# Operands of two channel pairs built ahead of the last gate slots, and output weights split inside the first scan steps

## The diff under test

`ends(0)` and `ends(1)` go ahead of the split of the fourth last gate slot on VectorE. The four splits of `p_ya` (one ScalarE copy and one VectorE subtraction each) leave the handover: one is done at the end of each of the scan steps 0 to 3, on ScalarE after the step's last state copy, on VectorE after `masked_gh(m + 1)`. TensorE waits for bank pair 0 ahead of `alpha_beta(0)` and for bank pair 1 behind it. The order of the group norms is as it was.

```diff
@@ ScalarE
             gate_out(p_gate.turns - 1, 1)
-            ahead(p_ya)
...
                     nc.scalar.activation(sv[0:C, m % 2, c + 1, :], ps[0:C, 2, 0:2 * C], ACT.Copy).then_inc(s_ready, 1)
+                if m < RING:
+                    ahead(p_ya, [m])
@@ VectorE
             for k in range(slots):
+                if k == slots - RING:
+                    ends(0)
+                    ends(1)
                 if k >= RING:
                     split_lo(p_gate)(p_gate.n0 + k, 0, k // p_gate.slots, k % p_gate.slots)
...
-            ahead(p_ya)
             for g in range(ZG):
                 dve.wait_ge(zs_in[g], 32)
             V.memset(sv[0:C, 0, 0, :], 0.0)
             V.memset(sv[0:C, 1, 0, :], 0.0).then_inc(sv_zero, 1)
...
             for m in range(2):
-                ends(m)
                 masked_ab(m)
...
                 if m + 1 < NM:
                     masked_gh(m + 1)
+                if m < RING:
+                    ahead(p_ya, [m])
@@ TensorE
             pe.wait_ge(z12_ready, ZG)
-            for b in range(2):
+            def gates_out(b):
                 pe.wait_ge(pair_free[b], (p_gate.q0 + 8 - b + 1) // 2)
...
+            gates_out(0)
             for c in range(NC_):
                 alpha_beta(0, c)
+            gates_out(1)
             w_products(0)
             values_t(0)
```

More of the change, by code:

```diff
@@ L1216, in ends @@
                                 pend[:, m, :].unsqueeze(2).broadcast_to((P, NC_, C)), ALU.mult).then_inc(dd_ready, 1)
+            slots = p_gate.chunks * p_gate.slots
+            for k in range(slots):
+                if k == slots - RING:
+                    ends(0)
+                    ends(1)
+                if k >= RING:
+                    split_lo(p_gate)(p_gate.n0 + k, 0, k // p_gate.slots, k % p_gate.slots)
+                for s in range(steps_by(k), steps_by(k + 1)):
+                    step(s)
+            for g in range(ZG):
+                dve.wait_ge(zs_in[g], 32)
+            V.memset(sv[0:C, 0, 0, :], 0.0)
+            V.memset(sv[0:C, 1, 0, :], 0.0).then_inc(sv_zero, 1)
             def gn_center(b):
```

## The program it belongs to

```python
proj = u @ w_in[i]
rw_seg, q, k, v, gate_a, gate_b = jnp.split(proj, col_split, axis=-1)
y_a = rwkv7_branch(...)            # ends in the scan below, then a group norm per head
y_b = diff_attention_branch(...)
merged = sigmoid(gate_a) * (y_a @ w_branch_a[i]) + sigmoid(gate_b) * (y_b @ w_branch_b[i])

def step(S, inp):                  # per head (16) and direction (2), over 256 tokens
    r_t, w_t, k_t, v_t, kk_t, a_t = inp
    sa = -jnp.einsum('dbhij,dbhj->dbhi', S, kk_t)
    S = (S * w_t[..., None, :] + sa[..., :, None] * (kk_t * a_t)[..., None, :]
         + v_t[..., :, None] * k_t[..., None, :])
    return S, jnp.einsum('dbhij,dbhj->dbhi', S, r_t)
```

## The kernel as it stood

| | |
|---|---|
| median of 3 runs | 2475.97 us (2475.59 to 2476.27) |
| profiled execution, its own time | 2474.4 us |
| its span | 2472.6 us |
| busy: PE, DVE, ACT, POOL | 2367.8 (96%), 1353.1 (55%), 1067.9 (43%), 140.7 us (6%) |
| chain that ended last | PE 90%, DVE 5%, DMA 2%, ACT 1% |
| granted PE clock, 1283 to 1291 us (last gate slots) | 1.00 |
| granted PE clock, 1291.5 to 1299.5 us (handover) | 0.80 |
| granted PE clock, 1299.5 to 1308 us (first inner products) | 0.78 |
| granted PE clock, 1308 to 1435 us (scans) | 1.00 |
| DMA rate, 1291.5 to 1299.5 us and 1308 to 1343 us | 184 and 25 GB/s |

### One profiled run, no edit

One profiled execution on the slowest core, in us unless ns is written; L12 is line 12 of the kernel. 1 busy time (PEld: TensorE's weight loads), 2 busy tenths in 40 slices (PEclk: granted clock), 3 DMA queues, 4 the chain that ended last, 5 costly groups with the idle time before them and its releaser, 6 DMA issues.

```text
span 2472.6 us, 32643 instructions
## 1 busy us (share of the span) xinstructions
PE 2367.8 (96%) x12491; PEld 1938.4 (78%) x12491; DVE 1353.1 (55%) x1615; ACT 1067.9 (43%) x1417; POOL 140.7 (6%) x201
## 2 busy tenths in 40 slices
PE   8999999999998999999989976798999999999997
PEld 6888888888887777777777755687888888888886
DVE  4455444444556557988434565565555444444455
ACT  5444433444445645544442224344544443444442
POOL 1000000000001002220101130000000000000000
PEclk9999999999999999999999987899999999999999
DMA  7666666666556565667961032375666656666654
GB/s 249 188 188 192 188 191 193 192 190 187 190 188 214 174 176 165 198 204 239 281 186 55 21 101 85 121 243 164 196 188 193 187 189 194 192 192 187 191 191 136
DMA packets 227793, 444.89 MB, mean 180 GB/s; under 512 B 23132, under 2 KB 25456, under 8 KB 226272
## 3 DMA queue, kind: packets, MB, share of 16 engines
q1 hardware_dynamic: 207872, 399.82, 53.3%
q0 software_dynamic: 9696, 38.69, 4.8%
q10 hardware_dynamic: 10112, 4.83, 0.7%
HBM read 423.88 MB, written 19.40 MB: 179 GB/s over the span
## 4 chain that ended last, share of the span: by engine, by line
PE 90%; DVE 5%; DMA 2%; ACT 1%; issue 1%; POOL 0%; ACTq 0%; DVEq 0%; SPq 0%; POOLq 0%
PE ps L1464 27%; PE ps L1466 26%; PE ps L1465 26%; DVE wlo L913 1%; DMA raw<-in_w_in 1%; PE ps L1699 1%; PE ps L1511 1%; PE ps L1740 1%; PE ps L1725 1%; PE ps L1715 1%; PE ps L1700 1%; PE ps L1741 1%; PE ps L1756 1%; PE ps L1760 0%; PE ps L1489 0%
## 5 line engine op out<-in xcount | busy, mean ns | idle before, releaser
L913 DVE TENSOR_TENSOR wlo<-raw,whi 128x1024 fp32r<-128x1024 f32 (+1 forms) x760 | 929.2, 1228 | 927.2 <-ACT whi L486 925.4
L486 ACT ACTIVATE whi<-raw 128x1024 fp32r<-128x1024 f32 (+1 forms) x760 | 800.6, 1058 | 1008.2 <-PE ps L1466 946.1
L1464 PE MATMUL ps<-whi,uhi 128*128 128x512 f32 (+1 forms) x2272 | 900.5, 396 | 11.4 <-DVE ulo L1236 6.0
L1465 PE MATMUL ps<-wlo,uhi 128*128 128x512 f32 (+1 forms) x2272 | 887.9, 391 | 0.0
L1466 PE MATMUL ps<-whi,ulo 128*128 128x512 f32 (+1 forms) x2272 | 887.6, 391 | 0.0
L1464 PEld LDWEIGHTS ps<-whi,uhi 128*128 128x128 f32 x2272 | 429.9, 189 | 110.8 <-issue 12.0
L1466 PEld LDWEIGHTS ps<-whi,ulo 128*128 128x128 f32 x2272 | 429.2, 189 | 89.5
L1465 PEld LDWEIGHTS ps<-wlo,uhi 128*128 128x128 f32 x2272 | 429.9, 189 | 84.8
L1464 PE MATMUL ps<-whi,hthi 128*128 128x512 f32 x704 | 274.2, 389 | 0.0
L1466 PE MATMUL ps<-whi,htlo 128*128 128x512 f32 x704 | 273.9, 389 | 0.0
L1465 PE MATMUL ps<-wlo,hthi 128*128 128x512 f32 x704 | 273.9, 389 | 0.0
(11 more groups left out here) (268 smaller groups left out, 1501.4 us busy)
## 6 DMA issues: line engine op xcount, KB each, us to landing
raw<-in_ffn_w_gu SPq DMA_DIRECT2D x352, 512.0 KB, 3.6
raw<-in_ffn_w_down SPq DMA_DIRECT2D x176, 512.0 KB, 4.3
raw<-in_w_in SPq DMA_DIRECT2D x160, 512.0 KB, 4.1
raw<-in_w_out SPq DMA_DIRECT2D x32, 512.0 KB, 4.6
raw<-in_w_branch_a SPq DMA_DIRECT2D x16, 512.0 KB, 4.8
raw<-in_w_branch_b SPq DMA_DIRECT2D x16, 512.0 KB, 3.8
gate_dram<-gst_g POOLq DMA_DIRECT2D x8, 512.0 KB, 5.4
gbuf<-gate_dram POOLq DMA_DIRECT2D x8, 512.0 KB, 4.2
```

The lines of the kernel that those rows point to most:

```text
L486: nc.scalar.activation(whi[:, s, :, 0:p.width], raw[:, s, :, 0:p.width], ACT.Copy).then_inc(hi_ready, 1)
L913: V.tensor_tensor(wlo[:, s, :, 0:p.width], raw[:, s, :, 0:p.width], whi[:, s, :, 0:p.width].bitcast(F32), ALU.subtract).then_inc(lo_ready, 1)
L1464: mm(o, at, w_, start=(j == 0 and k == 0), stop=False)
L1465: mm(o, at, l_, start=False, stop=False)
```

## Forecast, written ahead of the run

Where the change acts, TensorE was taken as the path. Of 8.3 us won at the handover 6.6 arrive, less 1.3 in the scans: 5.3 us, giving 2470.7 us, with 2468.3 to 2473.3 us in 8 of 10 cases.

## Timing with the edit

Run time stayed within half a per cent, down by 0.37%.

The changed kernel takes 2467.16 us (median of 6 runs, 2465.76 to 2468.66), the kernel before beside it 2476.12 us (6 runs, 2473.93 to 2479.21). The ratio is 0.9963, with a 95% interval of 0.9950 to 0.9975: 9.0 us less, between 6.2 and 12.4 us.

A forecast was written before the change was run, and what follows sets the result against it.

The forecast's parts named there:

- TensorE idles only for the last sigmoid: Handover: without splits, fills and pair 0's operand, first inner products start near 1292.9 instead of 1299.45; idle was 8.01 us.
- The clock no longer falls: First inner products: granted clock stays above 0.8, four products take 0.44 instead of 0.70 us, saving about 1.7 us.
- Not all of it arrives: Handover: `vb` lands near 1298, so `values_t` starts near 1298 to 1299 instead of 1305.02, gaining 6 to 7 us.
- the 8.3 us: Handover: claimed gain from the earlier first inner products plus about 1.7 us of shorter products, before the wait for `vb`.
- The splits cost 1.3 us in the scans: Four scan steps: 1.25 us VectorE splits ahead of `ends` delay product groups up to 0.8 us each, partly hidden; 1.3 us.
- The strongest way to the other side: Handover and scans: `vb` lands as late as before, each step with a split loses 1.25 us; about 2479 us.

## Afterwards

### Why the prediction was wrong

The forecast was 2470.7 us, 5.3 us less than before, with a range of 2468.3 to 2473.3 us; measured were 2467.16 us, 9.0 us less. The direction held, the size did not.

The main cause of the measured gain: four weight splits of the next product stood between the gates and the scans. They held VectorE for 5.03 us, and released four 512 KB loads, which held up the transfer of the first values, `vb`. With only the splits moved, and the operands made where they were before, the kernel took 2468.14 us, and the stretch from the last sigmoid to the first G and H products was 8.57 us, against 8.63 us with the whole change and 16.44 us before. With only the operands made earlier and the splits left, it was 14.47 us (2472.39 us). Each half of the splits' price is most of it by itself: four subtractions put back on VectorE without loads (5.15 us) gave 13.94 us in place of 8.63, four loads without VectorE's work 14.83 us. As both together gave 14.47 us, taking away one alone would have won little by these runs: the two waits run side by side. In the kernel before only VectorE's was seen: `vb` was in use at 1302.75, and TensorE came to need it at 1304.95.

Point by point:

- *TensorE idles only for the last sigmoid once the splits are gone, and starts near 1292.9.* Right: the idle time fell from 8.01 to 1.40 us, 6.6 us gained.
- *The clock no longer falls, worth 1.7 us.* Right: the granted clock stayed at 1.00 where it had been 0.80 and 0.78, and the stretch from the first inner products to the next ones shrank by 1.61 us. The old kernel with useless products in its gap, nothing else changed, kept a granted clock of 1.00, and its stretch from the last sigmoid to the G and H products was 1.8 us shorter.
- *Not all of it arrives: `vb` lands near 1298, so 6 to 7 of the 8.3 us remain (6.6 in the sum).* This step failed: it took off 1.7 us for the late `vb`, and the traces show 0.4 us, so that 7.8 us were gained and not 6.6. `vb` was issued at 1293.89 and in use at 1296.45. Counted from the last sigmoid of the old trace that is 1297.13, where the forecast had 1298 to 1299; TensorE waited 0.35 us for it. The estimate took the four weight loads away, but still gave the transfer more time than it needs without them; the prediction names nothing for that but the store of the gates. A 512 KB store of the gates, issued ahead of it and landing 3.2 us after its issue, was in flight beside it, and `vb` was in use 2.6 us after its issue; in the scans of the old kernel, without that store, it landed in 2.2 to 2.7 us. VectorE's work did not hold the transfer either: with four subtractions put back without their loads it took 2.3 us. The four weight loads did: with them back at the handover, beside the store, and nothing else changed, the time from issue to use was 6.9 us; it was 6.3 us in the old kernel. The issue itself came late as well, as the prediction had it: GpSimd's two copies ahead of it took 1.43 and 1.28 us beside VectorE's splits and 0.41 and 0.40 us without them. The Trainium skill, page "SBUF — State Buffer", section "Who interferes with whom", says that a VectorE instruction with two SBUF inputs contends with a GpSimd instruction that reads SBUF. The trace agrees in part: beside four subtractions that were put back without their loads, one copy took 1.28 us, the other 0.56 us.
- *The splits cost 1.3 us in the scans.* A little too much: 0.97 us between the two traces; the four other traces with splits in the scans have 138.0 us for them, the two without 136.96 us, 1.04 us apart. The figures that the prediction names for it (0.8 us in four steps, less 0.3 and three times 0.6 us) come to 1.1 us.
- *The strongest way to the other side, `vb` as late as before and 1.25 us lost per split, 2479 us.* It did not come about: neither half of it happened.

By the traces the change gains 7.81 - 0.97 = 6.84 us, where the sum had 5.3 us: 1.2 us of the miss is the price of the late `vb`, 0.3 us that of the splits in the scans. The other 2.1 us of the median difference are not shown to be the change's, and without them the time would have stayed within the range. 1.6 us of them are there because the traced execution of the kernel before was 1.7 us faster than its median, that of the changed kernel 0.1 us. In the eight profiled executions the last sigmoid starts anywhere between 1290.4 and 1294.6 us. The work ahead of it is the same but for up to two small operands, 0.4 us each on VectorE, and for the first loads of `w_branch_a`, held back in two of the eight. From the last norm's mean to the end of the span the eight differ by 1.1 us only. Some of the spread shows in the granted clock: over 745 to 765 us it was 0.74 in the trace whose sigmoid starts last and 0.83 in the other seven, and over 1125 to 1140 us 0.89 in four traces and 1.00 in the other four, those of both kernels among them. Why it differs from run to run was not tried and stays open. A range of 5 us was too narrow for a kernel whose own runs span 2473.93 to 2479.21 us.

### What to carry to other kernels

Work that is done early for the next phase can be on the path of this one: see what its engine, and the loads that it releases, hold up at the handover, and put it where both are idle. Where two waits end near each other, count what is left after taking away both, not one; here either wait alone, put back into the changed kernel, cost 5.3 and 6.2 of the 7.8 us. When a transfer lands late, name what it shares the DMA engines with before estimating how early it can land.

### What the runs showed of the hardware

- A 128 KB load was in use 2.6 us after its issue with one 512 KB store in flight, and 6.9 us with four 512 KB loads beside it as well; the DMA engines were busy 97% at 341 GB/s over the 6 us in which the wait for it lies. A 512 KB store issued at 1295.56 in that trace held ScalarE, which had to see it finished, until 1303.58, 8.0 us; in the changed kernel such a store landed in 3.2 us.
- A gap that moves costs the clock again. With VectorE's splits or subtractions behind the first inner products, or with the wait for `vb` there, TensorE idled 5.49, 4.64 or 4.67 us behind these products in place of ahead of them, and the next products took 1.97 in place of 1.09 us, at a granted clock of 0.60 to 0.69 over the rest of the stretch up to the G and H products.
